# Attention's order in a hybrid trunk layer: scores, outputs and value units placed anew

**Profiler page.** The page is one execution under the profiler, slowest core; times in us unless marked ns, Lnnn a source line. Parts: engine busy times, 40 slices in busy tenths (PEclk is TensorE's granted clock), DMA queues, the critical chain, the costliest instruction groups (busy, mean ns, idle before and its releaser), DMA issues.

```text
span 1243.8 us, 19794 instructions; the slowest of 8 cores (1232.8 to 1243.9 us)
## 1 busy us (share of the span) xinstructions
PE 1102.3 (89%) x6902; PEld 602.5 (48%) x6902; DVE 461.7 (37%) x994; ACT 387.4 (31%) x838; POOL 85.6 (7%) x161
## 2 busy tenths in 40 slices
PE   1389999999999989888999877888877999989998
PEld 0134434444434436555666534555533458646665
DVE  0341112321112375533545355566543235312211
ACT  2311110011111233334444447666564123311100
POOL 2000100000100001000001121111011000100000
PEclk9589999999999999999999889999977999999999
DMA  9982993036794202323143172200055805994211
GB/s 192 218 138 34 143 171 67 1 50 114 126 170 77 56 17 39 64 52 77 35 104 77 42 121 52 52 18 27 10 94 98 157 1 82 172 181 85 42 38 64
DMA packets 30450, 104.44 MB, mean 84 GB/s; under 512 B 7892, under 2 KB 17236, under 8 KB 21780
## 3 DMA queue, kind: packets, MB, share of 16 engines
q0 software_dynamic: 15920, 81.60, 39.0%
q1 hardware_dynamic: 14436, 21.59, 5.3%
HBM read 173.22 MB, written 11.55 MB: 149 GB/s over the span
## 4 chain that ended last, share of the span: by engine, by line
PE 71%; DMA 12%; ACT 7%; issue 5%; DVE 4%; POOL 1%; ACTq 0%; DVEq 0%; SPq 0%; POOLq 0%
PE ps L840 13%; PE ps L918 9%; PE ps L1036 8%; PE ps L957 7%; PE ps L1340 6%; DMA wring<-f1w 6%; PE ps L977 5%; PE ps L1025 4%; DMA arena<-xT 4%; PE ps L1020 4%; PE ps L1276 3%; DMA wring<-f2w 2%; ACT arena L1629 2%; PE ps L1354 2%; PE pst L863 1%
## 5 line engine op out<-in xcount | busy, mean ns | idle before, releaser
L840 PE MATMUL ps<-hh,wring 128*128 128x512 bf16 x1056 | 234.9, 383 | 14.4 <-DVE hh L1706 9.7
L1739 DVE TENSOR_TENSOR arena<-arena,ps 128x512 bf16<-128x512 f32 (+1 forms) x110 | 69.7, 634 | 301.8 <-PE ps L840 213.4
L840 PEld LDWEIGHTS ps<-hh,wring 128*128 128x128 bf16 x1056 | 102.6, 99 | 144.0 <-issue 26.1
L1427 ACT ACTIVATE arena<-ps 128x512 f32<-128x512 f32 (+1 forms) x110 | 60.9, 554 | 322.8 <-PE ps L840 229.9
L1036 PE MATMUL ps<-hh,wring 128*128 128x512 bf16 (+1 forms) x704 | 138.4, 346 | 4.6 <-ACT arena L1457 2.2
L957 PE MATMUL ps<-hh,wring 128*128 128x512 bf16 (+1 forms) x704 | 116.6, 328 | 5.6 <-DMA wring<-f2w 4.7
L918 PE MATMUL ps<-arena 128*128 128x512 bf16 x528 | 114.8, 379 | 0.0
L1036 PEld LDWEIGHTS ps<-hh,wring 128*128 128x128 bf16 x704 | 65.6, 99 | 62.7 <-issue 15.9
L957 PEld LDWEIGHTS ps<-hh,wring 128*128 128x128 bf16 x704 | 68.9, 98 | 52.7 <-issue 8.5
L918 PEld LDWEIGHTS ps<-arena 128*128 128x128 bf16 x528 | 51.4, 98 | 62.1 <-issue 0.4
L1025 PE MATMUL ps<-wring,hh 128*128 128x256 bf16 x576 | 74.0, 286 | 0.1
(11 more groups left out here) (237 smaller groups left out, 1288.2 us busy)
## 6 DMA issues: line engine op xcount, KB each, us to landing
arena<-w_ada POOLq DMA_DIRECT2D x18, 1024.0 KB, 16.4
wring<-w_ml POOLq DMA_DIRECT2D x14, 1024.0 KB, 8.6
wring<-f1w POOLq DMA_DIRECT2D x8, 1024.0 KB, 40.3
wring<-f2w POOLq DMA_DIRECT2D x8, 1024.0 KB, 14.4
arena<-w_mg POOLq DMA_DIRECT2D x6, 1024.0 KB, 24.7
arena<-f1w POOLq DMA_DIRECT2D x8, 704.0 KB, 20.9
arena<-f2w POOLq DMA_DIRECT2D x4, 1408.0 KB, 27.5
nC<-stage SPq DMA_DIRECT2D x16, 256.0 KB, 2.2
```

Source lines behind the costliest of these rows:

```text
L840: inst = E.matmul(ps[:, 0:n], wv[:, kc, j * 128:(j + 1) * 128], T.hh[:, g, kc, 0:n], start=(kc == 0), stop=(kc == KC - 1))
L1427: A.activation(out=T.sil[idx % 2][:, 0:n], in_=T.ps[2 * (idx % 3)][:, 0:n], func=AF.Silu).then_inc(S.sil, 1)
L1739: V.tensor_tensor(dst, T.sil[idx % 2][:, 0:n], T.ps[2 * (idx % 3) + 1][:, 0:n], ALU.mult).then_inc(S.mul, 1)
```

**Old kernel.**

| | us |
|---|---|
| time, median of 3 runs | 1348.37 |
| lowest and highest | 1254.36, 1349.44 |
| the profiled execution's own time | 1245.15 |
| its span on the slowest core | 1243.8 |
| spans of the eight cores | 1232.8 to 1243.9 |
| TensorE busy (share of the span) | 1102.3 (89%) |
| VectorE busy | 461.7 (37%) |
| ScalarE busy | 387.4 (31%) |
| TensorE on the chain of work that ended last | 71% of the span |

**Reference program.**

```python
def diff_attention(q, k, v, lam):          # q, k: (B, T, heads, 2, 64); v: (B, T, heads, 128)
    ...
        s = jnp.einsum('bqhcd,bkhcd->bhcqk', qi.astype(jnp.float32), kf) * scale
        pr = jax.nn.softmax(s, axis=-1)
        w = pr[:, :, 0] - lam * pr[:, :, 1]
        return jnp.einsum('bhqk,bkhv->bqhv', w, vf)
...
    att = diff_attention(q_att, keys, vals, lam)
    att = (rmsnorm(att, p['g_sub'][l]) * (1.0 - lam_init)).reshape(B, T, DA_WIDTH).astype(h.dtype)
```

**Patch.** Scores and outputs of a head are listed anew: the first prompt's scores of the next head stand ahead of the sample's output, the second prompt's output comes after two more scores, and the normalization steps shift by a token or two. Value units are three in the stream of each of the heads 1 to 6 (a stream is woven into the head before), three in the last recurrence head and three at the hand-over; before the change six and three were done by head 0, and the streams of heads 1 and 2 held two and one. `KC` comes two value units and one rotation later. `AO` waits for the exponentials half by half and, for a prompt, only for that prompt's value unit.

```diff
@@ -388,26 +388,34 @@
 
 def attn_fills(h):
     return ([("F", "aq", h, g) for g in range(2)], [("F", "ak", h, g) for g in range(3)],
-            [("F", "av", (h + 1) // 2, i) for i in {1: (3, 4), 2: (5,), 0: (), 7: ()}.get(h, (0, 1, 2) if h % 2 else (3, 4, 5))])
+            [("F", "av", (h + 1) // 2, i) for i in ((0, 1, 2) if h % 2 else (3, 4, 5)) if 0 < h < 7])
 
 
 def attn_stream(h):
 
     q, kk, v = attn_fills(h)
     v = v + [None] * 3
-    out = [q[0], kk[0], q[1], ("MS", h, "q0"), kk[1], ("MS", h, "k0"), kk[2], ("MS", h, "q1"), ("KC", h), v[0], ("PM", h, "q1"), v[1],
-           ("PM", h, "k1"), v[2], ("PM", h, "k2")]
+    out = [q[0], kk[0], q[1], ("MS", h, "q0"), kk[1], ("MS", h, "k0"), kk[2], ("MS", h, "q1"), v[0], ("PM", h, "q1"), v[1],
+           ("KC", h), ("PM", h, "k1"), v[2], ("PM", h, "k2")]
     return [t for t in out if t]
 
 
 def attn_core(h):
-    out = [("SC", h, 0)]
+
+    out = [] if h else [("SC", 0, 0)]
+    out.append(("SC", h, 1))
     if h:
-        out += [("SA", 2, h - 1), ("HA", h - 1)]
-    out += [("SC", h, 1), ("AO", 0, h), ("SC", h, 2)]
+        out.append(("SA", 2, h - 1))
+    out.append(("SC", h, 2))
+    if h:
+        out.append(("HA", h - 1))
+    out += [("AO", 0, h), ("SC", h, 3)]
     if h:
         out.append(("TA", h - 1))
-    return out + [("AO", 1, h), ("SC", h, 3), ("SA", 0, h), ("SC", h, 4), ("SA", 1, h), ("SC", h, 5), ("SC", h, 6), ("SC", h, 7), ("AO", 2, h)]
+    out += [("SC", h, 4), ("AO", 1, h), ("SA", 0, h), ("SC", h, 5), ("SC", h, 6), ("SA", 1, h), ("SC", h, 7)]
+    if h < 7:
+        out.append(("SC", h + 1, 0))
+    return out + [("AO", 2, h)]
 
 
 def mixer_order():
@@ -415,7 +423,7 @@
     o = [("F", "o", c, g) for c in range(8) for g in range(2)]
     out = o[:8] + [("GPX",), ("GPO",)] + o[8:] + F(of_head(0, "qkv")) + F(of_head(1, "qk")) + [("GTX",), ("GTO",)] + F(of_head(0, "x"))
     q0, k0, _ = attn_fills(0)
-    first = [("F", "av", 0, i) for i in range(6)] + q0 + k0
+    first = [("F", "av", 0, i) for i in range(3)] + q0 + k0
     rest = [F(of_head(1, "vx")), F(of_head(2, "qkvx")), F(of_head(3, "qkvx")), first]
     for h in range(4):
         core = core_tokens(h)
@@ -423,7 +431,7 @@
             core = core[:3] + [("HN", h - 1)] + core[3:6] + [("TR", h - 1, 0)] + core[6:8] + [("TR", h - 1, 1)] + core[8:]
         out += weave(core, rest[h])
         out.append(("SQ", 2, h))
-    v = [("F", "av", 1, i) for i in range(3)]
+    v = [("F", "av", 0, i) for i in range(3, 6)]
     out += [("HN", 3), v[0], v[1], ("TR", 3, 0), ("TR", 3, 1), ("MS", 0, "q0"), ("MS", 0, "k0"), v[2], ("MS", 0, "q1"), ("KC", 0),
             ("PM", 0, "q1"), ("PM", 0, "k1"), ("PM", 0, "k2")]
     for h in range(8):
@@ -1255,7 +1263,6 @@
             u, h = t[1:]
             n = AOTOK.index(t)
             p = h // 2
-            E.wait_ge(S.ex, 2 * SCTOK.index(("SC", h, u if u < 2 else 7)) + 2)
             if n:
                 E.wait_ge(S.od, n)
             else:
@@ -1263,13 +1270,15 @@
                 E.wait_ge(S.tf, len(ATOK))
                 E.wait_ge(S.nb, len(ATOK))
                 E.wait_ge(S.a_one, 3)
-            E.wait_ge(S.pv, max(FILL_AT[f][1] for f in FILLS if f[0] == "av" and f[1] == p))
+            E.wait_ge(S.pv, max(FILL_AT[f][1] for f in FILLS if f[0] == "av" and f[1] == p and (u == 2 or f[2] == u)))
             if u < 2:
                 E.wait_ge(S.vb, PVTOK.index(("av", p, u)) + 1)
                 ex, nkt = T.Ep[u], 2
             else:
                 ex, nkt = T.Es, 12
             for c in range(2):
+
+                E.wait_ge(S.ex, 2 * SCTOK.index(("SC", h, u if u < 2 else 7)) + 1 + c)
                 for qt in range(2):
                     for kt in range(nkt):
                         v = T.v2[p % 2][:, 2 * u + kt, h % 2, 0:129] if kt < 8 else T.cv[:, kt - 8, h, 0:129]
```

**Effect.** The kernel needs nearly the same time, 0.4% less.

| | before | changed |
|---|---|---|
| time, median of 15 runs, us | 1251.99 | 1244.57 |
| ratio to the kernel before, 95% interval | | 0.996 (0.9945 to 0.9976) |
| the profiled execution's own time, us | 1245.15 | 1248.72 |
| recurrence stretch, us | 207.2 | 208.8 |
| attention stretch, us | 218.2 | 212.0 |

The account below looks back on a forecast made before the run. TensorE sets the pace in attention, and only its 45.5 us of idle gaps can be won. About 12 us of waits less 3 us lost gives about 9 us off 1245.15: 1236 us, between 1224 and 1252.

Parts of the forecast that it names:

- the 12 us of waits taken away: Attention stretch: TensorE's waits at sample's output, norm column sums and prompt outputs shrink, with waiting per half, by about 12 us.
- 11.9 us of waits between scores: Attention stretch: TensorE's waits between scores, 11.9 us, were held to stay.
- 3 us lost on the three moved value units: Last recurrence head to attention heads 0 and 1: 5.8 us of value units move, no gain and 3 us lost.
- the clock: Attention heads: fuller heads could keep TensorE's clock up; sample's output took 5.28 us instead of 2.88 at lower clock; not counted.
- The slower outcome: First scores delay each output about 1.5 us in seven heads, recurrence's end loses 5.8 us: 1257 us; slower by over 2%: 0.05.
- Waits by half: Last attention head: waiting for the exponentials per half gives about 0.5 us.

Follow-up runs that it names:

- the kernel with the single gaps: The changed kernel with the transposes of the previous head's output two tokens later, behind the second prompt's output: 1257.89 us, ratio 1.006 to the kernel before.
- order alone: The changed kernel with the value units where they were before, the new order and waits by halves kept: 1245.71 us, ratio 0.9947 to the kernel before.

**Why the prediction was right in its direction and wrong in its size.**

The prediction was 1236 us, 9 us below the 1245.15 us of the profiled execution before, within 2%, and faster. The kernel became faster by 5.0 us (ratio 0.996, 0.9945 to 0.9976) and takes 1244.57 us. **The direction held; the gain was forecast too large.** The base also was too low: the median before, 1251.99 us, lies 7 us above that one execution, and read against it 1236 us is a gain of 16 us.

**The step that failed is the 12 us of waits taken away.** It summed the waits of three lines, 5 of 8.2 us for the sample's output, 4 of 5.3 us for the norm column sums, 3 of 5.9 us for the prompt outputs (and 0.5 for waiting half by half), as if what a line no longer waits were time gained. It held the 11.9 us of waits between scores to stay, and put a wait of the transposes of a head's output at nothing. All three waits did go, nearly whole. But 6 to 8 us came back as waits of the scores for the exponentials (11.9 to 18.8 us on the slowest core) and 6 us as a new wait of the transposes. All waits of the stretch fell by 9.2 us, 43.4 to 34.2, and not by 12.

The other term, 3 us lost on the three moved value units, came out larger in these two executions, whose recurrence alone scatters by as much as 3 us: TensorE worked 3.0 us longer in attention (the stretch less its waits), and the recurrence was 1.6 us longer. Of the units' 5.8 us of work only 3.0 show in attention. The prediction had named the clock as what could give some back, and did not count it: its mean in the attention stretch was 0.905 before and 0.92 after (medians of the cores), which over 175 us of TensorE's work comes to about 2.9 us (an estimate from these figures). So 9.2 less 4.6 us is the 4.6 us by which the two stretches together got shorter, where 12 less 3 was forecast.

**The main cause: in the middle heads (2 to 5) TensorE's waits are set in good part by ScalarE, which takes its work in order, so the new order gained 0.1 to 0.2 us a head there.** This is a middle head of the change on core 1 (start, length, engine, line, idle before):

```profile
839.40 2.89 PE L1285 MATMUL ps<-arena 128*128 128x129 bf16 x48
...
844.43 1.08 ACT L1630 ACTIVATE arena<-ps 128x512 bf16<-128x512 f32 x2 [4.30 <-PE ps L1259]
...
849.26 0.62 PE L1285 MATMUL ps<-arena 128*128 128x129 bf16 x8
...
850.02 0.40 PE L1259 MATMUL ps<-arena 64*128 64x256 bf16 x4
850.18 0.72 ACT L1607 ACTIVATE arena<-arena 128x512 f32<-128x512 f32 x1
...
850.81 0.28 ACT L1650 ACTIVATE arena<-arena,epst 128x6 f32<-128x6 f32 x1
...
851.44 0.60 ACT L1493 ACTIVATE nm_sqb<-ps 128x512 bf16<-128x512 f32 x1
851.74 1.09 DVE L2126 TENSOR_TENSOR arena<-arena 128x256 bf16<-128x256 f32 x3
851.93 0.68 ACT L1494 ACTIVATE nm_sqb<-ps,arena 128x512 bf16<-128x512 f32 x1
852.50 0.69 ACT L1601 ACTIVATE arena<-pst,epst 128x512 f32<-128x512 f32 x1
...
852.98 0.49 PE L1299 MATMUL pst<-idb,arena 128*128 128x128 bf16 x6 [0.72 <-DVE arena L2126]
...
853.28 0.63 ACT L1605 ACTIVATE arena<-arena 128x512 f32<-128x512 f32 x1
...
853.82 1.55 ACT L1638 ACTIVATE arena<-ps,arena 128x256 bf16<-128x256 f32 x4
...
854.78 0.38 PE L1259 MATMUL ps<-arena 64*128 64x256 bf16 x2 [0.97 <-ACT arena L1638]
...
855.51 0.38 PE L1259 MATMUL ps<-arena 64*128 64x256 bf16 x2 [0.35 <-ACT arena L1638]
```

The sample's second score (L1259, 256 keys, both halves) is done at 850.42 us, but its exponentials (L1638) start only at 853.82: ahead of them in ScalarE's list stand norms, squares, copies and the root of the output's norm, back to back. The Trainium skill, page "TensorE: Matmul & The Clock Gate", section "Architectural detail: the array is 16× 32×32, not 1× 128×128", says that ScalarE's queue is strictly first in, first out; the 3.4 us between that score and its exponentials agree. Whatever TensorE does next waits for something in that run, the transposes at 852.98 (by way of VectorE at 851.74) or the next scores at 854.78. A new order on TensorE gives the same wait another name. So a middle head at full clock took 27.4 us before and 27.2 to 27.3 after. One run shows it: with 2.05 us of ScalarE's work left out of each head and TensorE's unchanged, such a head took 26.0 us and the kernel 1237.81 us (ratio 0.9887, two executions). Two agree. With the transposes two tokens later their wait vanished and the scores' grew from 19.6 to 26.9 us on one core. With two more value units in head 1 of the kernel before, TensorE's work there rose by 1.6 us, ScalarE's 18.3 us stayed, and so did the head's 27.4 us. But 1.2 of 2.05 us is not all: TensorE's order counts too, as at the full clock a middle head took from 27.0 us (the second prompt's output one score earlier) to 28.2 (the transposes later). Nor was a second pair of score banks tried, with which TensorE could run further ahead of the exponentials.

**Where the 5 us lie.** Mostly in the last two heads, which have no value units, and of which the last has no projections at all for ScalarE to norm: the last output starts 18.6 us behind the one before it instead of 22.3, and head 6 takes 26.7 instead of 28.4. Some lines of the last head before, core 3:

```profile
922.47 0.86 PE L1251 MATMUL ps<-arena 64*128 64x256 bf16 x4 [0.83 <-ACT arena L1621]
923.59 0.61 PE L1276 MATMUL ps<-arena 128*128 128x129 bf16 x8 [0.26 <-issue]
925.76 1.07 PE L1251 MATMUL ps<-arena 64*128 64x256 bf16 x4 [1.55 <-ACT arena L1621]
...
928.58 1.02 PE L1276 MATMUL ps<-arena 128*128 128x129 bf16 x8 [1.00 <-DVE arena L2101]
...
938.53 4.31 PE L1276 MATMUL ps<-arena 128*128 128x129 bf16 x48 [1.05 <-ACT arena L1624]
```

and in the change:

```profile
922.68 0.86 PE L1259 MATMUL ps<-arena 64*128 64x256 bf16 x4 [0.83 <-ACT arena L1630]
923.90 0.61 PE L1285 MATMUL ps<-arena 128*128 128x129 bf16 x8 [0.36 <-issue]
924.82 0.58 PE L1259 MATMUL ps<-arena 64*128 64x256 bf16 x2 [0.30 <-ACT arena L1638]
...
927.30 0.80 PE L1299 MATMUL pst<-idb,arena 128*128 128x128 bf16 x6 [1.17 <-DVE arena L2126]
...
929.34 1.02 PE L1285 MATMUL ps<-arena 128*128 128x129 bf16 x8 [0.70 <-DVE arena L2110]
...
934.92 4.47 PE L1285 MATMUL ps<-arena 128*128 128x129 bf16 x48 [0.21 <-ACT arena L1633]
```

The three outputs (x8, x8, x48) waited 0.26, 1.00 and 1.05 us and now 0.36, 0.70 and 0.21; the scores ahead of them waited 0.83 and 1.55 us, now 0.83 and 0.30, while the transposes have a new 1.17. That is 4.7 us against 3.6; with the lines left out it is 6.8 against 4.8. The rest of the 3.9 us on this core is mostly that the last head's first scores now stand in the head before. Ahead of the last two heads the changes nearly cancel: head 0, from the first score on, is 1.7 us shorter, heads 1 and 2 are 1.5 and 0.9 us longer, with two of the moved units in head 1. With the second prompt's output moved back by one score, the last two heads took 29.0 and 19.6 us, yet the kernel was not measurably slower (0.997). With the first scores put back behind the output it took 1247.43 us (0.9988, 0.9973 to 1.0003), which says that they carry about 3 of the 5 us, by intervals that just touch, though its profile does not show where. How the gain is shared between these two moves stays open.

**The 3 us counted as lost for the value units: size right for the units alone, place wrong.** The prediction held that units moved into heads 0 and 1 would cost part of their 5.8 us there. The units alone, in the old order, made the kernel 2.8 us slower (ratio 1.0022, 1.001 to 1.0033), but attention did not grow: 217.9 us after 218.2, and head 1 took 27.4 us with three units as with one. Some of the units fell into gaps (the waits went from 43.4 to 41.3 us), and some were paid by the clock, which in head 1 was 0.85 to 0.94 before and 1.00 with three units on all cores. The recurrence grew, from 207.2 to 210.5 us, by giving work away. With six units in it it took 201 to 209 us on sixteen cores of two kernels; with three, 208 to 211 us on forty-eight cores of six kernels. The clock granted in its last 60 us was 0.83 to 0.94 with six and 0.77 to 0.86 with three; that the clock is the reason was not tested, and on core 1 it was 0.83 both before and with the units alone, while the recurrence went from 208.5 to 210.5 us. In the new order the units are neutral within the measurement (order alone 0.9947, whole change 0.996).

**The slower outcome,** outputs delayed by the first scores' waits and 1257 us, did not come. The sample's output starts right behind those scores, which waited 3.5 us in seven heads, 0.5 us each and not 1.5. The two terms as they stand, seven times 1.5 us and 5.8 us, do not make 1257 of 1245.15: added they give 1261, subtracted 1250.

**Waits by half.** The last head's output wait fell from 1.05 to 0.21 us; 0.8 us where 0.5 was counted. No run changed these waits alone; with the first scores put back, and so nearly the order of before ahead of the sample's output, its wait was 5.5 us in eight heads on core 1 where it had been 8.2, which agrees.

**What to carry to other kernels.**

A wait listed on the busiest engine is time to be gained only if what it waits for is not itself held up: look at what the releasing engine did in the microseconds before, and if it ran without a gap, shorten or reorder that engine's list, not the waiting one's. Check it by leaving out some of its work, which here gave 1.2 us a head where a new TensorE order gave 0.1 to 0.2. And filler work that is moved out of a stretch with gaps need not shorten that stretch: here 5.8 us of it left the recurrence, and the recurrence did not get shorter.

**What the runs showed of the hardware.**

Idle time in one piece cost the clock more often than the same place with split gaps. In a middle head whose gaps were 0.72, 0.97 and 0.35 us TensorE kept the full clock of 2.4 GHz; with one gap of 2.53 us it was granted 0.51 for the next 6.7 us, so near 1.2 GHz, and a value unit took 3.62 us instead of 1.91. That head took 30.6 us where it had been 27.2, and the kernel with the single gaps 1257.89 us. The Trainium skill, page "TensorE: Matmul & The Clock Gate", section "What's actually happening", says that the clock follows how busy TensorE has been of late; the fall behind the gap agrees with that. Neither outcome is certain: in heads 1 to 5 of the eight cores the clock fell behind the single gap in 31 of 40 and behind the split gaps in 16 of 40, and where it held, the head with the gap of 2.53 us took 28.2 us. What decides between the two was not tested.

More work went with a higher clock. In head 1, two more value units in the kernel before brought the granted clock from 0.94 to 1.00 on one core (0.85 to 0.94 before, 1.00 after, over all eight), and the head took 27.4 us either way.
